# Spreading a modulation product over other pairs, and moving a gating product from VectorE to GpSimd

### Which function is being tuned?

```python
cond_act = jax.nn.silu(cond)
for layer in range(DEPTH):
    shift, scale, gate = jnp.split(cond_act @ w_mod[layer] + b_mod[layer], 3, axis=-1)
    hm = rmsnorm(x, norm_g[layer]) * (1 + scale[:, None]) + shift[:, None]
    out = fc_mixer(hm, ...) if layer % 2 == 0 else ssd_mixer(hm, ...)
    x = x + gate[:, None] * out

def fc_mixer(h, w_in, conv_w, w_out, rows, row_len):
    proj = h @ w_in                                    # 1024 -> 6 * 1024
    u_a, z_a, b_b, c_b, v_b, z_b = jnp.split(proj, 6, axis=-1)
    y_a = real(fftn(u_a over tokens and group channels)) * silu(z_a)
    y_b = b_b * dwconv3(c_b * v_b, conv_w, rows, row_len)
    y_b = y_b * silu(z_b)
    return concatenate([y_a, y_b], axis=-1) @ w_out    # 2048 -> 1024
```

### What does the change do?

Tiles m of the modulation product are hung on other pairs and steps: the pairs now take tiles 0 to 21 instead of 0 to 17, the output projection 22 to 31, in steps 2, 4 and 9 to 16 instead of steps spread over 2 to 23. In b pairs there is none, in v and c pairs the tile comes at the end, in zb pairs in the middle (before at the end). The reductions of chunks 1 and 2, and the copies, stores and loads of the bias that go with them, come earlier. The gating product `cc * sz_b`, eight calls on 128 x 640, goes from VectorE to GpSimd.

```diff
--- before.py
+++ after.py
@@ -492,12 +492,12 @@
             xs = x[:, t, 512 * hh:512 * hh + 512]
             dve.tensor_tensor(xs, xs, g_tmp[:, t % 2, :], ALU.add).then_inc(x_updated, 1)
 
-        OUT_TILES = {2: 18, 4: 19, 8: 20, 9: 21, 10: 22, 11: 23, 13: 24, 14: 25, 15: 26, 16: 27, 20: 28, 21: 29, 22: 30, 23: 31}
+        OUT_TILES = {2: 22, 4: 23, 9: 24, 10: 25, 11: 26, 12: 27, 13: 28, 14: 29, 15: 30, 16: 31}
 
         def out_act(act, layer):
             first = 0 if layer else 2
             for n, q in list(enumerate(SPLITS[layer]))[first:]:
-                if layer == 0 and q == 12:
+                if layer == 0 and q == 8:
                     mod_row_act(act, 2)
                 y_split_act(act, layer, q)
                 out_units(act, split_hi, layer, n)
@@ -535,7 +535,7 @@
             for q in steps:
                 hh, kt = q // 16, q % 16
                 first, last = ((0, 15), (0, 15) if layer == 0 else (8, 7))[hh]
-                if layer == 0 and q == 12:
+                if layer == 0 and q == 5:
                     mod_reduce_pe(pe, 2, 5)
                 if layer == 0 and q == 16:
                     pe.wait_ge(row_copied, 3)
@@ -861,7 +861,7 @@
 
             if n == 7:
                 mod_reduce_pe(pe, 0, 4)
-            if n == 18:
+            if n == 15:
                 mod_reduce_pe(pe, 1, 4)
             if n == 2:
                 pe.wait_ge(act_freed, 4)
@@ -1176,7 +1176,7 @@
                                      in1=cc[:, j, p:p + 1], op0=ALU.mult, op1=ALU.add).then_inc(conv_step, 1)
             ctaps[0] += 3
 
-        MOD_TILE = {2: 0, 3: 2, 5: 5, 7: 8, 8: 11, 11: 12, 12: 13, 15: 14, 16: 15, 19: 16, 20: 17}
+        MOD_TILE = {2: 0, 3: 2, 5: 5, 7: 8, 8: 11, 9: 12, 11: 13, 12: 14, 13: 15, 15: 16, 16: 17, 17: 18, 19: 19, 20: 20, 21: 21}
 
         def pair_dve(dve, n):
 
@@ -1204,12 +1204,10 @@
             dve.tensor_tensor(dst[:, 0, H0], PS[:, BANK[B21], 0:HALF], s1, ALU.add).then_inc(combined, 1)
             if k == "b":
                 tap_right(dve, i, 0)
-            if n in MOD_TILE and k not in ("c", "zb"):
+            if n in MOD_TILE and k not in ("v", "c"):
                 mod_tile_dve(dve, MOD_TILE[n])
             if n < 23:
                 weights_dve(dve, n + 1)
-            if k == "c" and n > 8:
-                yb_dve(dve, i - 1, 0)
             dve.wait_ge(unit_used, base + T3 + 1)
             dve.wait_ge(combined, sums(n, U2))
             dve.tensor_tensor(u3, u2, PS[:, BANK[T3], 0:HALF], ALU.add).then_inc(combined, 1)
@@ -1270,13 +1268,9 @@
             if k == "za":
                 mod_tile_dve(dve, MOD_TILE[n] + 1)
                 mod_tile_dve(dve, MOD_TILE[n] + 2)
-            if k == "c" and n > 8:
-                yb_dve(dve, i - 1, 1)
             if n == 23:
                 split_lo(dve, OUT0 + 3, 3)
-                yb_dve(dve, 3, 0)
-                yb_dve(dve, 3, 1)
-            if n in MOD_TILE and k in ("c", "zb"):
+            if n in MOD_TILE and k in ("v", "c"):
                 mod_tile_dve(dve, MOD_TILE[n])
 
         def mod_tile_dve(dve, m):
@@ -1330,14 +1324,15 @@
             src = wm_src[0][:, k, 2048:3072] if c == 0 else wm_src[1][:, k, 1024 * (c - 1):1024 * c]
             pool.dma_start(mod_w[:, m % 2, :], src).then_inc(modw_landed[m % 2], 16)
 
-        def yb_dve(dve, i, j):
-
-            dve.wait_ge(conv_mult, 6 * i + (4, 6)[j])
-            dve.wait_ge(gates_done, 6 + 2 * i + j + 1)
-            dve.tensor_tensor(yT[:, 8 + 2 * i + j, :], cc[:, j, :], sz_b[:, j, :], ALU.mult).then_inc(yb_done, 1)
-
-        MOD_LOADS = {2: (2,), 3: (3, 4), 4: (5, 6), 5: (7,), 6: (8, 9), 7: (10,), 8: (11, 12), 9: (13,), 12: (14,), 13: (15,),
-                     16: (16,), 17: (17,), 20: (18,), 21: (19,)}
+        def yb_pool(pool, i):
+
+            for j in range(2):
+                pool.wait_ge(conv_mult, 6 * i + (4, 6)[j])
+                pool.wait_ge(gates_done, 6 + 2 * i + j + 1)
+                pool.tensor_tensor(yT[:, 8 + 2 * i + j, :], cc[:, j, :], sz_b[:, j, :], ALU.mult).then_inc(yb_done, 1)
+
+        MOD_LOADS = {2: (2,), 3: (3, 4), 4: (5, 6), 5: (7,), 6: (8, 9), 7: (10,), 8: (11, 12), 9: (13,), 10: (14,), 12: (15,), 13: (16,),
+                     14: (17,), 16: (18,), 17: (19,), 18: (20,), 20: (21,), 21: (22,), 22: (23,)}
 
         def pair_pool(pool):
 
@@ -1355,6 +1350,8 @@
                     t3_pool(pool, n + 1)
                 if n < 22:
                     t1_pool(pool, n + 2)
+                if n in (12, 16, 20):
+                    yb_pool(pool, (n - 12) // 4)
                 for m in MOD_LOADS.get(n, ()):
                     mod_load(pool, m)
                 if n == 4:
@@ -1363,13 +1360,14 @@
                     row_store(pool, 0)
                 if n == 9:
                     bias_load(pool, 2)
-                if n == 19:
+                if n == 16:
                     row_store(pool, 1)
-                if n == 21:
+                if n == 17:
                     bias_load(pool, 3)
-            for m in range(20, 32):
+            yb_pool(pool, 3)
+            for m in range(24, 32):
                 mod_load(pool, m)
-                if m == 27:
+                if m == 25:
                     row_store(pool, 2)
```

### Where does the old version spend its time?

How to read it: one execution, slowest core, us unless ns; L and a number is a source line. 1 busy time by engine, 2 the same in 40 slices (tenths; PEclk the granted TensorE clock), 3 DMA queues, 4 the chain that set the end, 5 groups by cost and what they waited for, 6 DMA issues and landing times.

```text
span 1146.0 us, 19438 instructions
## 1 busy us (share of the span) xinstructions
PE 1075.2 (94%) x6931; PEld 1000.0 (87%) x6931; DVE 884.4 (77%) x1585; ACT 560.4 (49%) x1154; POOL 316.6 (28%) x443
## 2 busy tenths in 40 slices
PE   5898999999999999999999999999999999879997
PEld 3798999999999877788899999999999999867785
DVE  2689888998989969677687878879696969675444
ACT  5343324334434433264565657575756666655322
POOL 1312212221222000031044443443443444443001
PEclk9899999999999999999999999999999999989999
DMA  9757666777867665423342524434343434363702
GB/s 326 229 126 175 158 153 152 153 176 157 192 138 169 243 214 157 114 102 111 96 122 71 161 75 126 118 102 138 88 138 106 133 111 129 97 226 101 284 19 92
DMA packets 213702, 165.55 MB, mean 144 GB/s; under 512 B 9020, under 2 KB 192676, under 8 KB 213236
## 3 DMA queue, kind: packets, MB, share of 16 engines
q1 hardware_dynamic: 185092, 135.85, 38.6%
q0 software_dynamic: 28096, 28.37, 12.9%
q10 hardware_dynamic: 432, 0.21, 0.1%
HBM read 151.62 MB, written 12.78 MB: 143 GB/s over the span
## 4 chain that ended last, share of the span: by engine, by line
PE 49%; DVE 25%; ACT 11%; issue 8%; DMA 4%; POOL 1%; SPq 0%; DVEq 0%; ACTq 0%; POOLq 0%
PE PS L527 16%; PE PS L857 11%; PE PS L1740 10%; DVE big L1950 4%; DVE big L1927 3%; DVE w_lo L914 3%; ACT big L1861 2%; DMA raw_w<-in_fc_w_in_dram 2%; ACT big L1873 2%; PE PS L1799 2%; DVE w_lo L302 2%; PE PS L789 1%; DVE big L1292 1%; DMA big<-l_scr 1%; ACT w_hi L296 1%
## 5 line engine op out<-in xcount | busy, mean ns | idle before, releaser
L909 ACT ACTIVATE w_hi<-raw_w 128x512 fp32r<-128x512 f32 x154 | 88.5, 623 | 140.8 <-DVE raw_w L939 101.2
L302 DVE TENSOR_TENSOR w_lo<-raw_w,w_hi 128x1024 fp32r<-128x1024 f32 x84 | 108.4, 1293 | 23.8 <-ACT w_hi L296 22.8
L1726 PE MATMUL PS<-h_hi,w_hi 128*128 128x320 f32 x480 | 118.2, 327 | 0.0
L857 PE MATMUL PS<-h_hi,w_hi 128*128 128x320 f32 x352 | 109.7, 312 | 2.7 <-DVE big L1223 2.5
L1726 PE MATMUL PS<-h_hi,w_lo 128*128 128x320 f32 x480 | 109.4, 309 | 0.0
L1726 PE MATMUL PS<-h_lo,w_hi 128*128 128x320 f32 x480 | 109.2, 309 | 0.0
L857 PE MATMUL PS<-h_hi,w_lo 128*128 128x320 f32 x352 | 108.8, 309 | 0.0
L857 PE MATMUL PS<-h_lo,w_hi 128*128 128x320 f32 x352 | 108.7, 309 | 0.0
L296 ACT ACTIVATE w_hi<-raw_w 128x1024 fp32r<-128x1024 f32 x84 | 88.0, 1050 | 36.0 <-PE PS L527 30.5
L914 DVE TENSOR_TENSOR w_lo<-raw_w,w_hi 128x512 fp32r<-128x512 f32 x154 | 100.8, 684 | 0.4 <-ACT w_hi L909 0.4
L1740 PE MATMUL PS<-w_hi,h_hi 128*128 128x256 f32 x320 | 94.2, 294 | 2.6 <-DVE big L1940 1.5
(11 more groups left out here) (276 smaller groups left out, 2949.2 us busy)
## 6 DMA issues: line engine op xcount, KB each, us to landing
raw_w<-in_fc_w_in_dram SPq DMA_DIRECT2D x110, 256.0 KB, 4.1
raw_w<-in_ssd_w_in_dram SPq DMA_DIRECT2D x48, 512.0 KB, 5.2
big<-l_scr SPq DMA_DIRECT2D x40, 512.0 KB, 4.3
big<-in_w_mod_dram POOLq DMA_DIRECT2D x32, 512.0 KB, 6.7
raw_w<-in_fc_w_in_dram POOLq DMA_DIRECT2D x44, 256.0 KB, 4.9
big<-in_w_mod_dram SPq DMA_DIRECT2D x16, 512.0 KB, 7.9
raw_w<-in_fc_w_out_dram SPq DMA_DIRECT2D x16, 512.0 KB, 4.5
raw_w<-in_ssd_w_out_dram SPq DMA_DIRECT2D x16, 512.0 KB, 7.7
```

Source lines behind the costliest of these rows:

```text
L302: dve.tensor_tensor(w_lo[:, slot, :], raw_w[:, slot, :], w_hi[:, slot, :].bitcast(F32), ALU.subtract).then_inc(lo_ready, 1)
L857: mm = pe.matmul(PS[:, BANK[r], 0:HALF], w[:, ws], h, start=(kt == 0 and j == 0), stop=(kt == 3 and j == 2))
L909: act.activation(qhi[r], t1_raw[n % 2] if r == T1 else qraw[r], ACT.Copy).then_inc(hi_ready, 3 if (n, r) == (23, B22) else 1)
L1726: mm = pe.matmul(PS[:, 2 * pair + s, 0:HALF], w[:, slot, ws], h[:, kt, s * HALF:(s + 1) * HALF], start=(kt == 0 and j == 0), stop=(kt == K ...
```

### How fast was the old version?

| | us |
|---|---|
| median of 3 runs (1147.84 to 1151.99) | 1150.66 |
| profiled execution, its own time | 1147.84 |
| its span, from first to last instruction | 1146.0 |
| PE busy in the span | 1075.2 |
| DVE busy | 884.4 |
| ACT busy | 560.4 |
| POOL busy | 316.6 |

### Faster or slower?

The kernel now needs 0.65% more time.

| | before | after |
|---|---|---|
| median us (6 runs each) | 1151.03 (1147.84 to 1153.87) | 1158.91 (1156.36 to 1159.74) |
| profiled execution, its own time | 1147.84 | 1158.46 |
| span | 1146.0 | 1156.7 |
| PE / DVE / POOL busy in the span | 1075.2 / 884.4 / 316.6 | 1077.8 / 891.9 / 332.0 |

The changed kernel is slower: ratio 1.0065, 95% interval 1.0051 to 1.0081, about 7.5 us (the medians lie 7.9 us apart). The profiled execution of before was the fastest of its runs, so the two traces lie 10.7 us apart, a little more than the medians.

What follows compares the result with a forecast made beforehand. TensorE was taken to bound both changed stretches. About 0 us in the pairs and -2.5 us with 1 us taken back in the output projection gave 1150.7 - 1.5, about 1149 us; predicted 1149.0 us, range 1144 to 1154.

Steps and rivals of the forecast that it cites:

- the strongest other way: Pairs and output projection: added v tiles starve TensorE before each b, mod loads hold up eight tiles; 1158 us; slower 0.09.
- The step that failed: In the pairs, GpSimd takes the gating products at about 2.0 us each in its own idle time; VectorE loses 0.82 each.
- The backlog: Pairs, per four-pair cycle, reaching b: +2.56 (v tile) - 2.56 (zb tile gone) - 1.64 us (products), so TensorE's waits shrink.
- The idle stretch in the zb pairs: Before the sum of the weights, VectorE has a hole of about 3 us, into which the zb tile moves.
- Two readings: In the pairs, TensorE waits 2.5 us for VectorE's last sum, each after a b pair; TensorE idles about 2.2 us.
- The output projection: Reduction ahead of step 5 removes TensorE's wait, -2.5 us; 1 us taken back for eight tiles in successive steps.

### Why was the prediction wrong?

The prediction said 1149 us, no change, with 1158 us as the strongest other way. The kernel took 1158.9 us against 1151.0 us before.

- **The main cause: the gating product on GpSimd stops VectorE.** The step that failed said that GpSimd takes the products, about 2.0 us each, in its own idle time, and VectorE is relieved of 0.82 us each. The length was right (2.1 us), the independence wrong: beside two products back to back one VectorE instruction, the split of a block of weights into its low part, took 4.2 to 4.6 us instead of 0.68, once in each of three cycles, so VectorE lost 3.5 to 3.9 us where it won 1.64. TensorE, which needs the sum that VectorE makes after the split, stood right behind the three holds for 1.9, 1.3 and 1.1 us, and for 11.6 us in all in the pairs, where it had been 2.5 us. With everything else changed and the products left on VectorE the kernel took 1152.6 us, against 1150.0 for the kernel before and 1158.9 for the changed one; with the product on GpSimd cut to 8 columns, its waits kept, it took 1152.1. With the products alone moved to GpSimd it took 1160.4 us; about 3 us of that is an estimate for a lower TensorE clock (granted 0.97 in the pairs instead of 1.00), and its one run at a mean clock of 0.988 took 1156.4. In the changed kernel the products cost 1158.9 - 1152.6 = 6.3 us by the medians, 8.0 us by the pair stage of the profiled runs.
- **The trace of before had it.** At several places in it a VectorE instruction with both inputs in SBUF that starts while a GpSimd instruction with two SBUF inputs runs is long. The timeline of the kernel before, just behind layer 0's output projection:

```profile
516.72 0.69 DVE L638 TENSOR_TENSOR h_lo<-big,h_hi 128x512 fp32r<-128x512 f32 x1 [1.26 <-ACT h_hi L622]
517.67 3.09 DVE L302 TENSOR_TENSOR w_lo<-raw_w,w_hi 128x1024 fp32r<-128x1024 f32 x2 [0.26 <-ACT w_hi L296]
...
516.76 1.78 POOL L638 TENSOR_TENSOR h_lo<-big,h_hi 128x512 fp32r<-128x512 f32 x1 [5.49 <-ACT h_hi L622]
```

Two splits took 3.09 us there, and the first of them 1.96 us, where the median of that line is 1.23; the instruction that had started 0.04 us ahead of GpSimd's kept its 0.69 us. The prediction did not set GpSimd's instructions beside VectorE's. The Trainium skill, page "SBUF — State Buffer", section "Who interferes with whom", says the same: a VectorE instruction with two SBUF inputs contends with a GpSimd instruction that reads SBUF, and whichever comes second waits. This case's traces agree that the two contend and that one stops, but not with a price of one instruction's length: the hold of 3.5 to 3.9 us is that of both products (3.62 us), not of one (2.1 us). And by the start times in the traces, which are rough for GpSimd, the held split had begun 0.02 to 0.42 us before the first product.

- **The backlog did not follow the sum.** The prediction took the backlog that reaches the b pair as a running total: a new tile in v, +2.56, against one moved out of the end of zb, -2.56, and the products, -1.64. Relief does not carry over like that. With the products on VectorE and the new tiles the cycle was 51.4 us against 50.1, with VectorE's work up by 2.6 us and its idle time down by only 1.3: the tile left the end of zb, where it had covered the wait for ScalarE and the next load (4.0 us now open over three cycles), to fill the idle stretch of about 3 us that VectorE had in each zb pair. With the four v tiles cut the kernel was 7.6 us faster than with them whole, 1.9 us for each 2.56 us of work. Slower by 0.27% (interval 0.13 to 0.41) is what the new placing of the tiles costs in all, where the prediction had about 0 in the pairs and a gain in all.
- **The idle stretch in the zb pairs was no slack.** The prediction put a tile into it. With VectorE held by the products and the tiles as before, VectorE still stood 8.4 us in all before the sum of the weights (9.6 us before): that wait ends with a load that VectorE's own last split of the b pair lets start, so it moves when VectorE is late.
- **Two readings were off.** The prediction called the sum that TensorE waits for VectorE's last of a pair, and put the waits behind the b pair. It is the fifth of seven sums, and TensorE stood for it at the end of the zb pair: at 233.5 us in the kernel before, just after VectorE's idle stretch of 227.9 to 231.0 us. The same rows give TensorE 2.5 us of idle time in the pairs, not 2.2.
- **The output projection was right, and a little undersized.** I gave -2.5 us for the reduction ahead of an earlier step and took back 1 us for eight tiles in successive steps. From VectorE's last sum of the last pair to the end of the tail the stretch became shorter by 2.7 us, in every run that had the new placing; TensorE's wait of 2.3 us was gone and its other one stayed at 0.4 us. The eight tiles held up nothing.
- **The other way named was of the right size for the wrong reason.** It gave 1158 us from the v tiles and the tile loads, which is luck. The v tiles were a real cost, but with the products back on VectorE the kernel lost only 2.7 us in all, and the loads cost nothing: VectorE waited 0.5 us for a tile in the pairs (0.9 us before) and for none in the output projection.

Whether the two parts simply add up is not settled. By medians the products alone cost 0.76% (0.48 to 1.04), the new placing alone 0.27% (0.13 to 0.41), and both 0.65% (0.51 to 0.81). In the pairs the profiled runs lost 10.5, 3.7 and 11.7 us, and of the 10.5 us about 3 are the estimate for the lower clock; without them the parts come to 11.2 us, close to the 11.7. Whether shorter products on GpSimd, placed where VectorE waits for a load, would hold nothing was not tried.

### What carries over to other kernels?

Before work is moved from VectorE to GpSimd, look in the trace for VectorE instructions that overlap GpSimd's: if they are longer there than elsewhere, the move can cost VectorE up to the whole time on GpSimd, which here was 3.5 to 3.9 us for two products against 1.64 us saved. It shows as a longer VectorE instruction and not as a wait, so compare the longest of a line with its median. An idle stretch of a nearly full engine is slack only if what ends it does not start from the same engine; a load that the engine's own last instruction releases moves with it. And work that stands in front of a wait covers it: moving it to another hole opens the first: here 4.0 us of waits appeared when a tile left its old place.

### What did the runs show of the hardware?

VectorE was not let in between two GpSimd products that stood back to back: one split of 0.68 us was held through both, 3.5 to 3.9 us in each of three cycles. What the operands are matters, and how the products follow each other, as the timeline of the changed kernel shows at the end of the pairs (start us, length us; the last two rows are the first split of the x2 group and the second product by themselves):

```profile
398.89 1.22 DVE L302 TENSOR_TENSOR w_lo<-raw_w,w_hi 128x1024 fp32r<-128x1024 f32 x1
400.02 0.48 DVE L1247 TENSOR_TENSOR big<-PS,big 128x320 f32<-128x320 f32 x1
400.42 4.71 DVE L302 TENSOR_TENSOR w_lo<-raw_w,w_hi 128x1024 fp32r<-128x1024 f32 x2
...
399.16 4.89 POOL L1332 TENSOR_TENSOR big<-big 128x640 f32<-128x640 f32 x2 [18.01 <-ACT big L1064]
...
400.42 2.20 DVE L302 TENSOR_TENSOR w_lo<-raw_w,w_hi 128x1024 fp32r<-128x1024 f32 x1
401.50 2.55 POOL L1332 TENSOR_TENSOR big<-big 128x640 f32<-128x640 f32 x1
```

The sum with one input in PSUM (PS) kept its 0.48 us beside the product. The two splits behind it took 4.71 us for 2.4 us of work, and GpSimd's two products took 4.89 us, against 3.62 us in pair 12, so both engines were held. Here they took turns: the first of the two splits ended at 402.62 us, between the end of the first product (401.5 us) and that of the second (404.05 us). The second product started only as the first one ended, where in pair 12 it had started 0.57 us ahead of that end; so the hold over both products goes with products that stand back to back.

Who comes first cannot be read from the starts alone. The split at 398.89 us had begun 0.27 us before GpSimd's product and kept its 1.22 us, but in the three c pairs of this kernel the held splits had begun 0.28, 0.37 and 0.02 us before the first product and were held all the same. There GpSimd had issued a load just before, here it had stood idle; with the product cut to 8 columns the same load was there and the longest split took 0.71 us, so the load alone does not hold VectorE.

Two inputs in SBUF are not needed for a hold either: in the kernel before, a TENSOR_SCALAR of VectorE on one 128 x 1,024 tile took 1.77 us at 510.05 us, beside a GpSimd instruction that had started 0.07 us ahead of it, where the median of its line is 0.75 us.

The Trainium skill, page "SBUF — State Buffer", section "SBUF: two separate sides", calls it "an **exclusive lock**, not a bandwidth split" between the two engines. The lengths here fit a full stop and not a sharing, except that the hold in the c pairs lasted over two instructions.
